# Third feed-forward's modulation steps spread anew, a's lower part moved behind a weight split, and h's two parts interleaved per 128-feature group

## What was changed

The modulation steps of the third feed-forward are handed to other places: the first 20 of 40 to places +6 to +43, the other 20 to +44 to +61; before it was 16 on +8 to +39 and 24 on +40 to +61. In the third and fourth feed-forward ScalarE makes a high split before it waits for the product y, and VectorE makes a low split between y and a's low part. The buffer of h holds, for each of the 8 feature groups, its high and low 256 columns side by side, so the 512-column product reads one run.

```diff
--- before.py
+++ after.py
@@ -116,8 +116,8 @@
 MODS_AT = {}
 
 
-def _spread(groups, places):
-    steps = [(l, p, j) for l, p in groups for j in range(8)]
+def _spread(groups, places, first=0, end=None):
+    steps = [(l, p, j) for l, p in groups for j in range(8)][first:end]
     for i, step in enumerate(steps):
         MODS_AT.setdefault(places[i * len(places) // len(steps)], []).append(step)
 
@@ -138,8 +138,8 @@
     _spread([(2, 0), (2, 2)], halves(START["ffn", 1] + 46, START["ffn", 1] + 64))
     _spread([(2, 3)], heads(2, 6, 10))
     _spread([(2, 4)], heads(2, 16, 19))
-    _spread([(2, 5), (3, 1)], halves(START["ffn", 2] + 8, START["ffn", 2] + 40))
-    _spread([(3, 0), (3, 2), (3, 3)], halves(START["ffn", 2] + 40, START["ffn", 2] + 62))
+    _spread([(2, 5), (3, 1), (3, 0)], halves(START["ffn", 2] + 6, START["ffn", 2] + 44), 0, 20)
+    _spread([(3, 0), (3, 2), (3, 3)], halves(START["ffn", 2] + 44, START["ffn", 2] + 62), 4, 24)
     _spread([(3, 4)], halves(START["mix", 3] + 6, START["ffn", 3] - 4))
     _spread([(3, 5)], halves(START["ffn", 3] + 8, START["ffn", 3] + 44))
 
@@ -247,7 +247,7 @@
         whi = sb("whi", [P, NSPL, 1024], f32r)
         wlo = sb("wlo", [P, NSPL, 1024], f32r)
         x = sb("x", [P, 2, D])
-        hHL = sb("hHL", [P, 2, KT, S], f32r)
+        hHL = sb("hHL", [P, KT, 2, S], f32r)
         gtb = sb("gtb", [P, 2, D])
         grow = sb("grow", [8, P])
         cB = sb("cB", [P, 3, D])
@@ -322,7 +322,7 @@
         s_glow, s_gsum, s_ulow, s_usum = (sem(n) for n in ("s_glow", "s_gsum", "s_ulow", "s_usum"))
 
         aH, aL = aHL[:, 0], aHL[:, 1]
-        hH, hL = hHL[:, 0], hHL[:, 1]
+        hH, hL = hHL[:, :, 0], hHL[:, :, 1]
         oH, oL = oHL[:, 0], oHL[:, 1]
         qT = att[:, 0:2048].rearrange("p (k t) -> p k t", k=8)
         kT = att[:, 2048:4096].rearrange("p (k t) -> p k t", k=8)
@@ -650,13 +650,17 @@
                     if late:
                         m.then_inc(s_half, 1)
 
+        def both_parts(k):
+
+            return hHL[:, k].rearrange("p a t -> p (a t)")
+
         def parted_step(o, wh, wl, k):
 
             if k == 0:
-                pe.matmul(two(o), wh, hHL[:, :, k, :], start=True, stop=False)
+                pe.matmul(o, wh, both_parts(k), start=True, stop=False)
                 return pe.matmul(o[:, 0:256], wl, hH[:, k, :], start=False, stop=False)
             pe.matmul(o[:, 0:256], wl, hH[:, k, :], start=False, stop=False)
-            return pe.matmul(two(o), wh, hHL[:, :, k, :], start=False, stop=(k == KT - 1))
+            return pe.matmul(o, wh, both_parts(k), start=False, stop=(k == KT - 1))
 
         def parted_boundary(first, b, ahead):
 
@@ -1676,9 +1680,9 @@
             if i >= 2:
                 act.wait_ge(s_mul, 11 * l + j - 1)
             act.activation(up_low(j), low_part(parted_bank(j, 1)), ACT.Copy).then_inc(s_ulow, 1)
+            hi(1)
             act.wait_ge(s_mul, 11 * l + j + 1)
             act.activation(aH[:, 2 * j:2 * j + 2, :], two(y), ACT.Copy).then_inc(s_ah, 1)
-            hi(1)
 
         def scalar_ffn(l):
             for j in range(11):
@@ -2284,10 +2288,13 @@
                     u = two(bank(7))
                 dve.wait_ge(s_silu, 11 * l + j + 1)
                 dve.tensor_tensor(out=y, in0=u, in1=y, op=ALU.mult).then_inc(s_mul, 1)
+                if l in PARTED:
+                    lo(1)
                 dve.wait_ge(s_ah, 11 * l + j + 1)
                 dve.tensor_tensor(out=aL[:, 2 * j:2 * j + 2, :], in0=y, in1=aH[:, 2 * j:2 * j + 2, :].bitcast(f32),
                                   op=ALU.subtract).then_inc(s_al, 1)
-                lo(1)
+                if l not in PARTED:
+                    lo(1)
 
 
         def pool_power(ss, n, sem_in, value, sem_out, made):
```

## What the kernel has to compute

```python
c_act = jax.nn.silu(c)
for i in range(DEPTH):
    mod = (c_act @ ada_w[i] + ada_b[i])[:, None, :]
    sh1, sc1, g1, sh2, sc2, g2 = jnp.split(mod, 6, axis=-1)
    a = rmsnorm_2(h, norm1[i]) * (1.0 + sc1) + sh1
    ...                      # attention (i = 0) or short convolution (i = 1)
    h = h + g1 * y
    h = h + g2 * swiglu(rmsnorm_2(h, norm2[i]) * (1.0 + sc2) + sh2, ffn_w_gate_up[i], ffn_w_down[i])

def swiglu(h, w_gate_up, w_down):
    g, u = jnp.split(h @ w_gate_up, 2, axis=-1)
    return (jax.nn.silu(g) * u) @ w_down
```

## The kernel as it stood

| | before |
|---|---|
| median of 3 runs | 1368.39 us (1364.52 to 1372.63) |
| the profiled execution's own time | 1364.44 us |
| its span | 1363.1 us |
| TensorE busy / weight loads | 95% / 83% |
| VectorE, ScalarE busy | 79%, 56% |
| mean DMA rate over the span | 235 GB/s |
| one modulation step (L1747), one low split (L1720) | 1222 ns, 1223 ns |
| one high split (L1213) | 1051 ns |
| third feed-forward, first gate product | 880.2 us |
| fourth feed-forward, first gate product | 1173.8 us |

### Profiler output for the unedited kernel

One profiled execution on the slowest core, in us unless ns is written; L12 is line 12 of the kernel. 1 busy time (PEld: TensorE's weight loads), 2 busy tenths in 40 slices (PEclk: granted clock), 3 DMA queues, 4 the chain that ended last, 5 costly groups with the idle time before them and its releaser, 6 DMA issues.

```text
span 1363.1 us, 20647 instructions
## 1 busy us (share of the span) xinstructions
PE 1297.8 (95%) x8024; PEld 1134.4 (83%) x8024; DVE 1080.2 (79%) x1691; ACT 768.2 (56%) x1330; POOL 45.2 (3%) x74
## 2 busy tenths in 40 slices
PE   4999899999999889999989999899999899999998
PEld 3898799998798689998777776688878799788887
DVE  6887788887868788889887877788888887777753
ACT  4755845553856675554675667755543644655541
POOL 0022000000014100000000000000000000000000
PEclk9999999999999989999999999899999999899999
DMA  9966587679577544667835342177789576347560
GB/s 374 375 243 225 186 296 287 264 293 361 199 293 282 194 155 178 256 261 275 312 124 187 138 163 85 63 277 276 280 306 361 214 282 258 124 185 279 216 227 35
DMA packets 46738, 319.96 MB, mean 235 GB/s; under 512 B 5216, under 2 KB 5808, under 8 KB 9648
## 3 DMA queue, kind: packets, MB, share of 16 engines
q1 hardware_dynamic: 46640, 318.63, 61.9%
HBM read 317.51 MB, written 1.10 MB: 234 GB/s over the span
## 4 chain that ended last, share of the span: by engine, by line
PE 57%; DVE 21%; ACT 8%; DMA 8%; issue 5%; SPq 0%; POOL 0%; ACTq 0%; DVEq 0%; POOLq 0%
PE mat L659 9%; DVE wlo L1720 8%; PE mat L732 6%; PE mat L734 6%; PE mat L736 6%; PE mat L658 5%; ACT whi L1213 4%; DVE raw L1747 4%; PE mat L694 4%; PE mat L696 4%; PE mat L695 4%; DMA raw<-in_down 2%; DVE tmp L2267 2%; DMA raw<-in_mod 2%; PE mat L1102 2%
## 5 line engine op out<-in xcount | busy, mean ns | idle before, releaser
L1720 DVE TENSOR_TENSOR wlo<-raw,whi 128x1024 fp32r<-128x1024 f32 x393 | 474.5, 1223 | 141.9 <-ACT whi L1213 140.5
L1213 ACT ACTIVATE whi<-raw 128x1024 fp32r<-128x1024 f32 x393 | 403.9, 1051 | 183.0 <-DMA raw<-in_down 69.1
L694 PE MATMUL mat<-hHL,whi 128*128 128x256 f32 x1080 | 308.2, 285 | 3.5 <-DVE tmp L2267 3.4
L695 PE MATMUL mat<-hHL,whi 128*128 128x256 f32 x1080 | 305.5, 283 | 0.0
L696 PE MATMUL mat<-hHL,wlo 128*128 128x256 f32 x1080 | 305.5, 283 | 0.0
L1747 DVE SCALAR_TENSOR_TENSOR raw<-raw,cB 128x1024 f32<-128x1024 f32 x180 | 218.1, 1222 | 10.3 <-DMA raw<-in_mod 10.0
L659 PE MATMUL mat<-hHL,whi 128*128 128x512 f32 x616 | 222.8, 400 | 0.0
L694 PEld LDWEIGHTS mat<-hHL,whi 128*128 128x128 f32 x1080 | 207.1, 192 | 8.1 <-DVE tmp L2267 4.7
L695 PEld LDWEIGHTS mat<-hHL,whi 128*128 128x128 f32 x1080 | 207.2, 192 | 0.1
L696 PEld LDWEIGHTS mat<-hHL,wlo 128*128 128x128 f32 x1080 | 207.1, 192 | 0.0
L658 PE MATMUL mat<-hHL,wlo 128*128 128x256 f32 x616 | 173.6, 282 | 0.0
(11 more groups left out here) (237 smaller groups left out, 1882.0 us busy)
## 6 DMA issues: line engine op xcount, KB each, us to landing
raw<-in_mod SPq DMA_DIRECT2D x89, 1024.0 KB, 5.3
raw<-in_qkv SPq DMA_DIRECT2D x46, 1024.0 KB, 7.0
raw<-in_gate SPq DMA_DIRECT2D x44, 1024.0 KB, 5.3
raw<-in_up SPq DMA_DIRECT2D x44, 1024.0 KB, 5.1
raw<-in_down SPq DMA_DIRECT2D x44, 1024.0 KB, 6.1
raw<-in_wo SPq DMA_DIRECT2D x16, 1024.0 KB, 4.9
begin<-in_mod SPq DMA_DIRECT2D x6, 1024.0 KB, 17.1
gtb<-gates SPq DMA_DIRECT2D x8, 512.0 KB, 7.0
```

Source lines behind the costliest of these rows:

```text
L694: pe.matmul(o, wh[:, k, :], hH[:, k, :], start=(k == 0), stop=False)
L695: pe.matmul(o, wh[:, k, :], hL[:, k, :], start=False, stop=False)
L1213: act.activation(whi[:, n % NSPL, :], raw[:, f % NRAW, 1024 * h:1024 * h + 1024], ACT.Copy).then_inc(s_hi, 1)
L1720: dve.tensor_tensor(out=wlo[:, n % NSPL, :], in0=raw[:, f % NRAW, 1024 * h:1024 * h + 1024], in1=whi[:, n % NSPL, :].bitcast(f32), op=ALU. ...
```

## Timing with the edit

Change in run time: -0.32%.

| | before | after |
|---|---|---|
| median | 1367.15 us (1362.29 to 1372.63, 22 runs) | 1362.47 us (1357.94 to 1369.24, 22 runs) |
| ratio | | 0.9968, 95% interval 0.9958 to 0.9978 |
| profiled execution / its span | 1364.44 / 1363.1 us | 1363.81 / 1362.5 us |
| third feed-forward: first gate product | 880.2 us | 883.5 us |
| its down product, first to last start of the third product line | 63.2 us | 61.0 us |

The kernel became 4.7 us faster in the median, 0.32%. The two profiled spans differ by 0.6 us only; the stretches ahead of the change already differ by 3.3 us (883.5 against 880.2), with the same instructions. So the spans say little, and the stretches between fixed marks say more.

A forecast was written before the change was run, and what follows sets the result against it. TensorE was taken to bound the third feed-forward, except for up to 4.5 us of weight supply in its down product. From 1368.4 us, 3 (plan) and 2.5 (layout) were subtracted: 1362.9, forecast as 1363 us, between 1357.5 and 1369.

The forecast's parts named there:

- The down product can win at most 4.5 us, and they look like transfers: Third feed-forward's down product takes 63.2 us, the fourth's 58.7; better weight supply wins at most 4.5 us, apparently transfers.
- that hole: Just ahead of the third feed-forward's down product, 12 us hold only 9.68 us of TensorE work.
- The plan saves 3 us, through 1 MB and three steps less: Third feed-forward: 1 MB less (3.0 us) and three steps' VectorE work less (3.7 us) overlap; counted 3 us together.
- its way to slower: 20 steps in 18 down halves delay the last down weights 1.5 us, layout gives nothing; run near 1370 us.
- Moving a's low part and the splits only fills idle time, and adds nothing: Moving a's lower part and the splits mostly fills VectorE and ScalarE idle time; nothing added to the forecast.
- The layout saves 2.5 us: Both feed-forwards' 512-column products read one run; gain bounded at 7.5 us, a third taken, 2.5 us.
- the difference between 350 ns a pair and 339 ns: Gate and up pair measured at 350 ns against 339 from the down product's 226 ns plus half; 11 ns gain bound.
- 11 ns times 704 pairs: Upper bound on the layout's gain over both feed-forwards, given as 7.5 us.
- a large fixed cost of its own: The 256-column product probably has its own fixed cost, so only a third of the layout's 7.5 us was taken.

## Afterwards

### Why the prediction hit the time and missed two of its steps

Each row of the table is a kernel with the named part of the change. "20/20" puts 20 modulation steps ahead of the third feed-forward's down product and 20 into it, "24/16" 24 and 16; before it was 21 and 19. The first column says how long after the first down product VectorE starts its sum of the last gate group, and the next three hold TensorE's stall on that sum, its waits for low weight splits, and the down product from first to last start.

| kernel | last gate sum against first down product | stall | waits for low splits | down product | ratio |
|---|---|---|---|---|---|
| before | +3.1 us | 2.3 | 1.3 | 63.2 | 1 |
| layout alone | +3.5 | 2.7 | 0.4 | 64.4 | 1.0007 |
| 24/16 plan alone | +3.4 | 2.6 | 0 | 61.6 | 1.0009 |
| ScalarE's order alone | +3.0 | 2.2 | 0 | 62.8 | 0.9983 |
| 20/20 plan alone | +0.1 | 0 | 2.9 | 62.8 | 0.9986 |
| order alone | +0.8 | 0 | 1.0 | 60.5 | 0.9977 |
| the change | -2.5 | 0 | 1.7 | 61.0 | 0.9968 |
| the change, 24/16 | -3.9 | 0 | 0 | 58.7 | 0.9959 |

(us; one profiled execution each, ratios from 9 to 22 runs of each kernel.)

**The time.** 1363 us was forecast, with 1357.5 to 1369; 1362.5 us was measured, 4.7 us under before (5.5 us were forecast). The main cause of the gain is in the third feed-forward: VectorE no longer comes late to the sum of the last gate group. That sum frees the PSUM banks that the down product needs, and TensorE stood 2.3 us for it. With only the order on ScalarE and VectorE changed, the stall was gone, the down product took 60.5 us instead of 63.2, and the kernel was 3.1 us faster. The change's own down product is 2.2 us shorter; its waits for low splits are no shorter than before (1.7 us against 1.3).

**The down product can win at most 4.5 us, and they look like transfers.** The bound on the product was right and reachable: with 24 steps ahead of the down product, 16 in it and the new order and layout the product takes 58.7 us, as the fourth's. The reason given was half wrong. Of TensorE's waits only those for the last splits (1.3 us) hang on transfers directly. The larger part, 2.3 us, was the stall on the gate sum. It stood in the waits before the change, as the one wait of the down product that names a PSUM reader and not a split. The prediction counted VectorE's steps next to that hole but did not name the sum. A transfer had a part in the lateness (a 2.2 us wait of VectorE at 998.8 us), yet with the order alone changed a like wait of 2.3 us stayed and the stall went.

**The plan saves 3 us, through 1 MB and three steps less.** The plan alone gave a ratio of 0.9986, 1.9 us (0.7 to 3.3). The three steps less in the last gate and up halves did remove the stall. But the down part itself holds one step more than before (20 against 19), TensorE reaches the late weights sooner, and it waited 2.9 us for them instead of 1.3. That is the delay which the prediction named as its way to slower (1.5 us); it came, and the removed stall outweighed it.

**Moving a's low part and the splits only fills idle time, and adds nothing.** This step failed. The order alone gave 0.9977, 3.1 us (1.5 to 4.8), the largest median of the single parts, though the intervals overlap (the plan's is 0.7 to 3.3). The idle time was real: in the ten whole groups ScalarE waited 21.9 us for the product y, and VectorE 7.0 us for a's high part. But these waits stood in an in-order queue ahead of the splits and sums that TensorE needed later. With the order changed, and nothing else, the last gate sum came 0.8 us behind the first down product instead of 3.1. Most of the 7.0 us was thus taken up elsewhere; 2.3 us of it, or of the waits for high splits that went with it, had reached TensorE. VectorE was 81% busy from 985 to 998 us before (10.59 of 13 us), so its idle time was not free. ScalarE's half alone doesn't do it: the stall stayed at 2.2 us. VectorE's half alone wasn't run. Nor does a bolder plan make the old order good: with 24 and 16 steps the tail's waits vanish, the stall is 2.6 us although no transfer holds VectorE up there, and the time is that of before (1.0009).

**The layout saves 2.5 us.** It shows no saving: alone 1.0007 (0.9993 to 1.002), and gate and up halves start 2.78 and 2.82 us apart with either layout. The mis-sized term was the difference between 350 ns a pair and 339 ns. (11 ns times 704 pairs is 7.7 us and not 7.5; a third of it is 2.6.) It is not the price of reading two runs, since it stays with one. Nor has the 256-column product a large fixed cost of its own, as the prediction supposed: it takes 115 ns to the next start, 2 ns over half of 226. The 512-column product takes 234 ns there, 8 ns more than in the down product, with either layout; why is open. The Trainium skill, in "SBUF — State Buffer", section "Door 1: The DMA port swizzle", says that consecutive accesses to the same 16-byte line go at full bandwidth and that each access that crosses to a new line costs something. Both layouts are made of the same number of whole lines, since a run is 256 float32 long, and by that rule the layout makes no difference. The trace agrees: 2.797 and 2.795 us a half.

So the prediction was lucky in its sum: one overestimate (layout, 2.5 us too much) and one underestimate (order, 3.1 us too little) nearly cancelled.

**What stays open.** The down product accounts for 2.2 of the 4.7 us. With ScalarE's half of the order alone the kernel was faster (0.9983) although the stall stayed, so the stall does not explain every gain. The clock has a small part: over all their runs the mean granted clock was 0.9892 with the change and 0.9880 in the 31 runs of before, and among the runs of one kernel a straight line through time and clock falls by 0.4 to 0.9 us for each 0.001, which makes an estimate of 0.5 to 1.1 us. The order alone ran at 0.9881 and was 3.1 us faster all the same. Part of the rest may be the clock after the stall: in two of the four kernels that still stall (the layout alone, ScalarE's half alone), the clock then fell to its lower level, 1.2 GHz. With the layout alone the down product took 64.4 us, 5.7 over the 58.7; its two kinds of wait explain 3.1, so some 2.6 us remain, most of it in the stretch that shows the lower clock. The profiled execution of before shows no such fall, and how often it happens in others wasn't measured. Single traces also differ at the beginning of each feed-forward, where the same instructions took 8.1 us for the first two halves in one execution (2.70 + 5.42) and 6.1 us in another (1.89 + 4.18), with a granted clock of 0.65 and 1.00 over the first 8 us. The Trainium skill ("TensorE: Matmul & The Clock Gate", "What's actually happening") says that the number of slow products at a kernel's start varies from run to run of the same kernel. These two traces, of kernels with the same code up to there, show a spread of that kind at a feed-forward's start.

### What to carry to other kernels

Where an engine runs in order and serves both the present stage and the next one, try to put the work that the next stage waits for ahead of its waits on the other engine, and judge its idle time by the lag it leaves at the stage's end, not by its busy share. When a wait names the reader of a PSUM bank, look at how late that reader is against the first product that needs the bank, before you look at bytes: with 16 instead of 19 modulation steps left in the down product and the old order, TensorE still stood 2.6 us for the sum. Several parts of a change may remove the same stall, so measure them alone and together before adding them up.

### What the runs showed of the hardware

- Two 256-column runs 8 KB apart and one 512-column run are read by TensorE at the same pace: 2.797 and 2.795 us for a half of 16 products, in which a 512-column product takes 234 ns to the next start and a 256-column one 115 ns. In the down product a 512-column product takes about 226 ns.
- A hole of 2.7 us in TensorE's work, after over 110 us at the full clock, was followed by the lower clock: 0.84 and 0.59 granted in two 3 us stretches from the hole on, with 9 products in 3 us against 15. So was one of 2.2 us (ScalarE's half of the order alone: 0.81 and 0.62, 10 products). A hole of 2.6 us (24/16 in the old order) and one of 2.3 us (before) were not. So the length of the hole does not decide it in these four traces.
